# Decoder layer on eight cores: the opening reordered, the squares of its first norm moved to GpSimd

## The chip, the cores and the metric

The kernel runs on the 8 cores of one Trainium2 chip. Each core computes 128 of the 1024 tokens of one decoder layer (it also computes the 128 tokens ahead of its own as far as attention and convolution need them). No core sends anything to another. The metric is the device time in microseconds of the slowest core, as the median of several runs.

The engines are named as in the profile: PE is TensorE's products, PEld its weight loads, DVE is VectorE, ACT ScalarE, POOL GpSimd, SP SyncE, which here only issues DMAs.

## The reference

```python
x = x + 0.5 * swiglu_ffn(rms_norm(x, ffn1_norm[l]), ffn1_w_gu[l], ffn1_w_down[l])
h = rms_norm(x, mix_norm[l])
q, k, v, c_pre, b_post, u, g_attn, g_conv = split_cols(h @ w_in[l], IN_WIDTHS)
attn = sliding_window_gqa(q, k, v, positions, rel_bias, sinks[l])
conv = b_post * short_conv(c_pre * u, conv_w[l])
merged = jax.nn.sigmoid(g_attn) * attn + jax.nn.sigmoid(g_conv) * conv
x = x + merged @ w_out[l]
x = x + memory_cross_attention(rms_norm(x, xattn_norm[l]), rms_norm(mem, mem_norm[l]), ...)
x = x + 0.5 * swiglu_ffn(rms_norm(x, ffn2_norm[l]), ffn2_w_gu[l], ffn2_w_down[l])
return rms_norm(x, final_norm)
```

`rms_norm` divides by the root of the mean square over 1024 channels; `swiglu_ffn` is `(silu(gate) * up) @ w_down` with 2816 inner channels. All is float32. The change concerns the first line.

## The kernel before

The weights come as one stream of blocks, 128 partitions by 1024 float32 (512 KB), in the order of use (`stream`). A float32 product is made of three faster ones. ACT rounds a block to float32r (the high part, line 873), DVE subtracts to get the remainder (the low part, line 1149), the activations hT are split in the same way, and PE adds high x high, high x low and low x high (`three`, lines 485 to 487). Six split blocks fit into `wsp` and eight raw ones into `raw`. SP fetches a block as soon as the low part of the block eight places earlier is made.

The first norm is folded in: hT holds x transposed times the norm's gains, and the reciprocal root `rstd` of each token scales gate and up after the product, at silu (line 937) and at the product with up (line 1308). So the first products need no norm, but the first silu does.

The opening is written out by hand on each engine. Step ("gu", 0, 0), the gates and ups of the first 256 inner channels, uses blocks 0 to 3. These and the transposed x come as eight slices of 384 KB: slice kt has channels 128 kt to 128 kt + 127 of x for 256 tokens (`early`) and half a block of weights (`early_half`). For each slice ACT makes hT's high part (line 882) and the half block's (line 914), DVE the low parts (lines 1161 and 1200), and PE six products, three for each of two tiles of 128 tokens. Step ("gu", 0, 1) uses blocks 4 to 7, whole. After it PE transposes the first activations (`turn_act`, line 554), which need silu and so `rstd`.

`rstd` comes from x by tokens, `xs`, 1 MB that SP fetches behind block 7: ACT squares and sums one tile (line 918), DVE the other (`square_halo`, line 1226), ACT takes the root (line 922) and DVE the reciprocal (line 1168). The residual adds to `xs` at the end of this FFN.

Between the low parts DVE works on the positions for the attention bias. `split_positions` (lines 1218 to 1221) waits for their DMA (`ipos`, 193.5 KB, issued by POOL at line 414 once the second halves of two blocks are rounded) and lies between the low parts of blocks 5, 6 and 7:

```python
e.wait_ge(pos_in, 16)
step(e.tensor_scalar(ihigh[:, :], ipos[:, :], 16, None, ALU.arith_shift_right),
     e.tensor_scalar(ilow[:, :], ipos[:, :], POS_HIGH - 1, None, ALU.bitwise_and))
keep(SPLIT + 1)
```

`keep(n)` makes the parts of all blocks below n that are not made yet. Ahead of everything PE makes 15 products of ones (line 643) to be warm.

Of the kernel before, what the change touches and what calls it, by code (L numbers as in the profile page):

```python
# [14 lines left out]
P = 128  # L15
D, S, F, M = 1024, 1024, 2816, 256
# [24 lines left out]
WARM_UP = 15  # L41
# [105 lines left out]
def build(nc, x, mem, memT, weights, consts, places, final_gain, out):  # L147
    with ExitStack() as ctx:
# [70 lines left out]
        first_in = [sem(f"first_in{kt}") for kt in range(DT)]  # L219
        half_high, half_low = sem("half_high"), sem("half_low")  # L220
# [12 lines left out]
        squared, halo_squared = sem("squared"), sem("halo_squared")  # L233
# [41 lines left out]
        px = pt  # L275
        first = begin[:, :].rearrange("p (k n) -> p k n", k=DT)
# [90 lines left out]
        @block.sync  # L367
        def _(sp):
            def fetch(k):

                if k >= RAW:
                    n = RING[k - RAW]
                    if n in WHOLE:
                        sp.wait_ge(block_done, n + 1)
                    else:
                        sp.wait_ge(*lows(n))
                sp.dma_start(raw[:, k % RAW:k % RAW + 1, :], laid(RING[k], 1)).then_inc(raw_in[k % RAW], 16)

            def fetch_ahead(k):
                sp.wait_ge(block_done, END[("mk", 5)])  # L380
                n = 2 * AHEAD_PAIRS[k]
                sp.dma_start(ahead[:, 2 * k:2 * k + 2, :], laid(n, 2)
                             ).then_inc(ahead_in[k], 16)

            for kt in range(DT):
                sp.dma_start(first[:, kt, :], weights[kt * P * SLICE:(kt + 1) * P * SLICE].rearrange("(p n) -> p n", p=P)  # L386
                             ).then_inc(first_in[kt], 16)
            for k, n in enumerate(RING):
                fetch(k)
                if n == RAW - 1:  # L390
                    sp.dma_start(xs[:, :, :], x).then_inc(x_in, 16)
                if n in AHEAD_AT:
                    fetch_ahead(AHEAD_AT.index(n))
            sp.wait_ge(scaled_out[0], 1)
            sp.dma_start(out[:, hs(0)], result[:, hs(0)]).then_inc(out_done, 16)
            sp.wait_ge(out_done, 32)

        @block.gpsimd
        def _(pool):
# [6 lines left out]

            pool.memset(ident[:, :], 0.0).then_inc(made_consts, 1)
# [5 lines left out]
            pool.wait_ge(high_made, 2)  # L413
# [68 lines left out]
        def _(pe):  # L482
# [11 lines left out]

            def rows(step, blocks, outs, tokens, source, norm=None, in_the_middle=None):

                for b in blocks:
                    n = block_at(step, b)
                    if n >= HALVED:
                        pe.wait_ge(*lows(n))  # L500
                    for k in range(2):
                        kt = 2 * b + k
                        if n < HALVED:
                            pe.wait_ge(*((half_low, n + 1), lows(n))[k])
# [25 lines left out]
            def gate_up(f, c, in_second_block):  # L530
                tiles = tiles_of(f)
                if f == 0 and c >= 2:
                    pe.wait_ge(act_made, per_tile(f, c - 1 - (c == 2), 1))
                if f == 1 and c >= 2:
                    pe.wait_ge(act_made, per_tile(f, c - 2, 0))
                order = [(c, b) for b in range(4)]
                if f == 1 and c < 2:
                    order = ([(0, 0), (0, 1), (1, 0), (0, 2), (0, 3)], [(1, 1), (1, 2), (1, 3)])[c]
                for d, b in order:
                    rows(("gu", f, d), (b,), [gu_bank(f, d, i) for i in range(len(tiles))],  # L540
                         [tok(t) for t in tiles], hT, norm=3 * f if d == 0 else None,
                         in_the_middle=in_second_block if (d, b) == (0, 1) else None)

# [317 lines left out]
        def _(e):  # L861
# [47 lines left out]
            e.wait_ge(const_in, 16)  # L909
            for kt in range(2 * HALVED):  # L910
                n, k = divmod(kt, 2)
                e.wait_ge(first_in[kt], 16)
                high(0, kt, early(kt))
                e.activation(wsp[:, n, 0, hs(k)], early_half(n, k), ACT.Copy).then_inc((half_high, high_made)[k], 1)
            emitted = HALVED
# [6 lines left out]
            e.activation(rstd[:, 0, 0:2], ss[:, 0:2], ACT.Sqrt, bias=epst[:, 0:1], scale=1.0 / D).then_inc(rooted, 1)  # L922

            def ffn(f):
# [7 lines left out]
                for c in range(CHUNKS):  # L932
# [8 lines left out]
                    if f == 0 and c == MEM_AT:  # L941
                        e.wait_ge(mem_in, 32)
                        square_root((0, 1), 4, memtok, 1)
# [20 lines left out]
            square_root((0, 1), 1, xs, 3)  # L964
# [104 lines left out]
            square_root((1,), 2, xs, 5)  # L1069
# [51 lines left out]
            square_root((1,), 3, xs, 6)  # L1121
            ffn(1)

            for half in range(2):
                e.wait_ge(x_added, ADDED[3] + half + 1)
                e.wait_ge(squared, 7 + half)
                e.activation(junk[:, hs(half)], xs[:, 1, hs(half)], ACT.Square, accum_out=ss[:, half:half + 1]
                             ).then_inc(squared, 1)
            e.wait_ge(squared, 9)
# [9 lines left out]
        def _(e):  # L1139
# [62 lines left out]
            emitted = HALVED  # L1202
# [20 lines left out]

            def square_halo():
                e.wait_ge(x_in, 16)
                e.scalar_tensor_tensor(out=sil[:, :, :, :].rearrange("p a b n -> p (a b n)"), in0=xs[:, 0, :], scalar=1.0,
                                       in1=xs[:, 0, :], op0=ALU.mult, op1=ALU.mult, accum_out=ss[:, 0:1]
                                       ).then_inc(halo_squared, 1)
                reciprocal(0, (0, 1), 1)
                keep(SPLIT + 3)  # L1230
# [103 lines left out]
            square_halo()  # L1334
            e.wait_ge(made_consts, 3)
            e.wait_ge(x_in, 16)
# [5 lines left out]
            e.wait_ge(half_summed, 1)  # L1342
            add_residual(0, 0, 0.5)
# [152 lines left out]
            e.wait_ge(squared, 8)  # L1496
# [118 lines left out]
```

## Time and profile before

| | us |
|---|---|
| median of 3 runs (lowest to highest) | 500.58 (500.31 to 500.87) |
| profiled execution, slowest core (6), first to last instruction | 498.1 |
| all cores of it | 495.3 to 498.1 |
| busy in that span: PE, DVE, ACT, POOL | 484.8, 350.5, 314.8, 41.3 |

The profile is of one execution; what lies around its span is not itemised in it, and the median of the runs is 2.5 us above the span. A row's time is from the start of the span of its core. "Idle before" is the time for which the engine stood ahead of a row, with what released it. A product is shown with its whole passage through PE (0.39 us); one starts every 0.23 us.

### The profile page before, as it was taken

The page shows a single profiled execution, that of the slowest core. Times are in us where ns is not written, and L with a number is a line of the kernel's source. Part 1 is how long each engine was busy: PE and PEld are TensorE (multiplying, and loading weights), DVE is VectorE, ACT ScalarE, POOL GpSimd, SP SyncE. Part 2 cuts the span into 40 slices and gives each one's busy share as a digit, 9 for nine tenths or more (in the row PEclk, how much of TensorE's full clock was granted, in tenths as well). Part 3 has the DMA queues.
Part 4 walks back from the last instruction along what each step waited for, and adds up shares of the span by engine and source line. Part 5 has one row for each costly group of instructions (what it writes and reads, how often), then busy time and mean ns, then how long its engine had stood idle before and what let it go on. Part 6 is the DMA issues. An engine that isn't in the chain of part 4 may idle for free.

```text
span 498.1 us, 8487 instructions; the slowest of 8 cores (495.3 to 498.1 us)
## 1 busy us (share of the span) xinstructions
PE 484.8 (97%) x2680; PEld 409.9 (82%) x2680; DVE 350.5 (70%) x447; ACT 314.8 (63%) x452; POOL 41.3 (8%) x75
## 2 busy tenths in 40 slices
PE   7999999999999999999999999999999999999994
PEld 6778888888888888988999888988888868888883
DVE  3679764765977567664335978986933979998893
ACT  4676344437545434584257898768764899888773
POOL 0203210110110000011121001200001000000001
PEclk9999999999999999999999999999999999999999
DMA  7996998645645755539486998999899999988951
GB/s 218 326 339 197 268 334 288 197 141 215 230 131 192 250 155 217 178 113 309 168 249 207 299 321 284 276 345 346 237 332 340 335 309 335 321 287 236 320 206 42
DMA packets 34874, 125.67 MB, mean 252 GB/s; under 512 B 4176, under 2 KB 4304, under 8 KB 34448
## 3 DMA queue, kind: packets, MB, share of 16 engines
q1 hardware_dynamic: 31632, 114.57, 69.1%
q0 software_dynamic: 2912, 10.23, 7.7%
q8 instruction: 23, 0.38, 0.3%
q10 hardware_dynamic: 288, 0.34, 0.2%
q14 instruction: 19, 0.16, 0.1%
HBM read 124.53 MB, written 0.59 MB: 251 GB/s over the span
## 4 chain that ended last, share of the span: by engine, by line
PE 92%; DMA 3%; ACT 1%; issue 1%; DVE 1%; SPq 1%; ACTq 0%; DVEq 0%
PE bank L485 26%; PE bank L487 26%; PE bank L486 25%; PE bank L526 6%; DMA raw<-in_weights 3%; PE bank L554 2%; PE bank L716 1%; PE bank L592 1%; SPq L386 1%; PE bank L702 1%; PE bank L610 1%; PE bank L691 1%; PE bank L821 1%; PE bank L802 1%; ACT wsp L873 1%
## 5 line engine op out<-in xcount | busy, mean ns | idle before, releaser
L873 ACT ACTIVATE wsp<-raw 128x1024 fp32r<-128x1024 f32 x188 | 196.3, 1059 | 94.5 <-PE bank L487 78.1
L1149 DVE TENSOR_TENSOR wsp<-raw,wsp 128x1024 fp32r<-128x1024 f32 x188 | 222.0, 1225 | 15.8 <-ACT wsp L873 14.7
L485 PE MATMUL bank<-wsp,hT 128*128 128x512 f32 x376 | 149.1, 397 | 4.1 <-DVE wsp L1200 2.2
L487 PE MATMUL bank<-wsp,hT 128*128 128x512 f32 x376 | 146.7, 390 | 0.0
L486 PE MATMUL bank<-wsp,hT 128*128 128x512 f32 x376 | 146.4, 389 | 0.0
L485 PEld LDWEIGHTS bank<-wsp,hT 128*128 128x128 f32 x376 | 70.6, 188 | 20.3 <-issue 6.6
L487 PEld LDWEIGHTS bank<-wsp,hT 128*128 128x128 f32 x376 | 70.6, 188 | 15.1
L486 PEld LDWEIGHTS bank<-wsp,hT 128*128 128x128 f32 x376 | 70.7, 188 | 13.8
L485 PE MATMUL bank<-wsp,actT 128*128 128x512 f32 x132 | 53.4, 404 | 0.0
L487 PE MATMUL bank<-wsp,actT 128*128 128x512 f32 x132 | 51.6, 391 | 0.0
L486 PE MATMUL bank<-wsp,actT 128*128 128x512 f32 x132 | 51.4, 390 | 0.0
L1308 DVE SCALAR_TENSOR_TENSOR act<-bank,rstd,sil 128x256 f32<-128x256 f32 x33 | 14.9, 479 | 26.8 <-ACT sil L937 26.0
L526 PE MATMUL bank<-hF,raw 128*128 128x130 f32 x256 | 30.0, 275 | 0.0
L526 PEld LDWEIGHTS bank<-hF,raw 128*128 128x128 f32 x256 | 29.2, 190 | 0.1
L487 PEld LDWEIGHTS bank<-wsp,actT 128*128 128x128 f32 x132 | 24.8, 188 | 5.5
L486 PEld LDWEIGHTS bank<-wsp,actT 128*128 128x128 f32 x132 | 24.9, 188 | 4.7
L485 PEld LDWEIGHTS bank<-wsp,actT 128*128 128x128 f32 x132 | 24.8, 188 | 4.5
L937 ACT ACTIVATE sil<-bank,rstd 128x256 f32<-128x256 f32 x33 | 14.4, 471 | 15.4 <-PE bank L487 15.3
L1262 DVE SCALAR_TENSOR_TENSOR hot<-rep,held,inrange 128x1024 bf16<-128x1024 bf16 x8 | 10.3, 1283 | 18.6 <-PE bank L592 18.5
L403 POOL DMA_DIRECT2D rep<-rel_dram x32 | 15.8, 500 | 81.5 <-DVE hot L1262 78.0
L485 PE MATMUL bank<-memhT,wsp 128*128 128x256 f32 x64 | 18.5, 289 | 0.0
L486 PE MATMUL bank<-memhT,wsp 128*128 128x256 f32 x64 | 18.1, 283 | 0.0
(187 smaller groups left out, 516.7 us busy)
## 6 DMA issues: line engine op xcount, KB each, us to landing
raw<-in_weights SPq DMA_DIRECT2D x204, 512.0 KB, 8.0
begin<-in_weights SPq DMA_DIRECT2D x8, 384.0 KB, 8.9
ahead<-in_weights SPq DMA_DIRECT2D x3, 1024.0 KB, 12.1
rep<-rel_dram POOLq DMA_DIRECT2D x32, 64.0 KB, 5.6
xs<-in_x SPq DMA_DIRECT2D x1, 1024.0 KB, 20.1
begin<-in_mem POOLq DMA_DIRECT2D x1, 1024.0 KB, 11.6
begin<-in_memT POOLq DMA_DIRECT2D x1, 1024.0 KB, 16.3
ahead_bias<-in_weights POOLq DMA_DIRECT2D x1, 1024.0 KB, 13.1
```

Source lines behind the costliest of these rows:

```text
L386: sp.dma_start(first[:, kt, :], weights[kt * P * SLICE:(kt + 1) * P * SLICE].rearrange("(p n) -> p n", p=P)).then_inc(first_in[kt], 16)
L403: pool.dma_start(rep[32 * g:32 * g + 32, r % 2, :], bass.AP(rel_dram, (g * KEYS // 4 + r * KPR) * P, [[0, 32], [1, KPR * P]])).then_inc(re ...
L485: pe.matmul(o, lhs[0], rhs[0], start=start, stop=False)
L486: pe.matmul(o, lhs[0], rhs[1], start=False, stop=False)
L487: return pe.matmul(o, lhs[1], rhs[0], start=False, stop=stop)
L526: ins = pe.matmul(o[:, 0:CONV_TOK], come(block)[:, kt * P:(kt + 1) * P], hF[:, kt, :], start=kt == 0, stop=kt == DT - 1)
L554: ins = pe.transpose(turn_bank(f)[:, k * W + i * P:k * W + (i + 1) * P], act[:, c % 2, i, k * P:(k + 1) * P], ident[:, :])
L873: e.activation(wsp[:, slot(n), 0, :], come(n), ACT.Copy).then_inc(high_made, 1)
L937: e.activation(sil[:, c % 2, i, :], gu_bank(f, c, i)[:, 0:FC], ACT.Silu, scale=rstd[:, 3 if f else 0, t:t + 1]).then_inc(silu_done, 1)
L1149: e.tensor_tensor(wsp[:, slot(n), 1, :], come(n), wsp[:, slot(n), 0, :].bitcast(F32), ALU.subtract).then_inc(low_made, 1)
L1262: e.scalar_tensor_tensor(out=hot[:, :, :].rearrange("p k q -> p (k q)"), in0=rep[:, r % 2, :], scalar=lim[:, 1:2], in1=inrange[:, :], op0= ...
L1308: e.scalar_tensor_tensor(out=act[:, c % 2, i, :], in0=gu_bank(f, c, i)[:, FC:], scalar=rstd[:, 3 if f else 0, t:t + 1], in1=sil[:, c % 2, ...
```

## The change

- For the eight slices ACT rounds the weights first and hT second, DVE makes the weights' low part first and hT's second, and PE (`halves`) starts the high x high products of both tiles when the high parts are there, then high x low, then low x high, each behind its own wait. There are as many products as before.
- Block 4 is fetched as two DMAs of half its columns, and rounded, split and multiplied by halves.
- Warm-up has 12 products instead of 15.
- The sums of squares for the first norm come from x transposed. POOL squares each slice's x and adds the squares up over the slices (8 products and 7 additions of 128x256, in `result`), and PE sums over the partitions with two products with a column of ones (`sum_squares`), ahead of block 5. ACT takes the root from PSUM. The two squares from `xs` on ACT and DVE go.
- POOL issues the positions' DMA behind the squares, and once the second halves of four blocks are rounded.
- SP fetches `xs` behind block 44 instead of block 7. DVE waits for it at the residual.

```diff
-WARM_UP = 15
+WARM_UP = 12
+HALVED_TOO = 4
+X_AFTER = 44
...
@@ SP
+                if RING[k] == HALVED_TOO:
+                    sp.dma_start(raw[:, k:k + 1, hs(0)], laid(RING[k], 1)[:, :, hs(0)]).then_inc(first_half_in, 16)
+                    sp.dma_start(raw[:, k:k + 1, hs(1)], laid(RING[k], 1)[:, :, hs(1)]).then_inc(raw_in[k], 16)
...
-                if n == RAW - 1:
+                if n == X_AFTER:
                     sp.dma_start(xs[:, :, :], x).then_inc(x_in, 16)
...
@@ POOL
+            def square_slice(kt):
+                pool.wait_ge(first_in[kt], 16)
+                if kt == 0:
+                    pool.tensor_tensor(sums_of_squares, early(0), early(0), ALU.mult).then_inc(x_squares, 1)
+                    return
+                pool.tensor_tensor(square_of[kt % 2], early(kt), early(kt), ALU.mult).then_inc(x_squares, 1)
+                pool.wait_ge(x_squares, 2 * kt)
+                pool.tensor_tensor(sums_of_squares, sums_of_squares, square_of[kt % 2], ALU.add).then_inc(x_squares, 1)
...
-            pool.wait_ge(high_made, 2)
+            for kt in range(DT):
+                square_slice(kt)
+            pool.wait_ge(high_made, HALVED_TOO)
             pool.dma_start(ipos[:, :], places).then_inc(pos_in, 16)
...
@@ PE
+            def halves(n, b, outs, tokens, source):
+                for k in range(2):
+                    kt = 2 * b + k
+                    high, low = parts(n, k * HALF, (k + 1) * HALF)
+                    pe.wait_ge(*((half_high, n + 1), (high_made, n + 1))[k])
+                    if n < HALVED:
+                        pe.wait_ge(h_high, channel(0, kt))
+                    for o, cols in zip(outs, tokens):
+                        pe.matmul(o, source[:, 0, kt, cols], high, start=kt == 0, stop=False)
+                    pe.wait_ge(*((half_low, n + 1), (low_made, n + 1))[k])
+                    for o, cols in zip(outs, tokens):
+                        pe.matmul(o, source[:, 0, kt, cols], low, start=False, stop=False)
+                    if n < HALVED:
+                        pe.wait_ge(h_low, channel(0, kt))
+                    for o, cols in zip(outs, tokens):
+                        ins = pe.matmul(o, source[:, 1, kt, cols], high, start=False, stop=kt == DT - 1)
+                return ins
...
+            def sum_squares():
+                pe.wait_ge(x_squares, 2 * DT - 1)
+                for t in range(2):
+                    ins = pe.matmul(bank[7][:, t:t + 1], sums_of_squares[:, tok(t)], ones[:, 0:1], start=True, stop=True)
+                ins.then_inc(x_summed, 1)
...
@@ ACT
-                high(0, kt, early(kt))
                 e.activation(wsp[:, n, 0, hs(k)], early_half(n, k), ACT.Copy).then_inc((half_high, high_made)[k], 1)
+                if kt == 0:
+                    e.wait_ge(const_in, 16)
+                high(0, kt, early(kt))
...
-            e.wait_ge(x_in, 16)
-            e.activation(junk[:, :], xs[:, 1, :], ACT.Square, accum_out=ss[:, 1:2]).then_inc(squared, 1)
-            e.wait_ge(squared, 1)
-            e.wait_ge(halo_squared, 1)
+            e.wait_ge(x_summed, 1)
...
@@ DVE
-                low(0, kt, early(kt))
                 e.wait_ge((half_high, high_made)[k], n + 1)
                 e.tensor_tensor(wsp[:, n, 1, hs(k)], early_half(n, k), wsp[:, n, 0, hs(k)].bitcast(F32), ALU.subtract
                                 ).then_inc((half_low, low_made)[k], 1)
+                low(0, kt, early(kt))
...
             split_positions()
-            square_halo()
+            reciprocal(0, (0, 1), 1)
```

How the order changes on POOL, at the start of its program. Before, the positions' DMA stands first:

```order
L410 AFFINE_SELECT ident<-ident 128x128 [waits made_consts]
L414 DMA ipos<-in_places 128x387 [waits high_made]
L418 TENSOR_SCALAR tabs<-held 128x64 [waits const_in]
L421 TENSOR_TENSOR tab_rest<-held,tabs 128x64 [waits tab_part]
L418 TENSOR_SCALAR tabs<-tab_rest 128x64 [waits tab_less]
```

Now the squares of slice 0, then a product and an addition for each of the slices 1 to 7 (`result` holds squares and sums; the last two slices are shown), stand ahead of it:

```order
L422 TENSOR_TENSOR result<-begin 128x256 [waits first_in6]
L424 TENSOR_TENSOR result<-result 128x256 [waits x_squares]
L422 TENSOR_TENSOR result<-begin 128x256 [waits first_in7]
L424 TENSOR_TENSOR result<-result 128x256 [waits x_squares]
L435 DMA ipos<-in_places 128x387 [waits high_made]
L439 TENSOR_SCALAR tabs<-held 128x64 [waits const_in]
```

The DMA moved behind fifteen operations. On DVE, from the low parts of block 4 on, the order now is (before, it was the same but for block 4 in one piece, and with the squares of the halo's tile, line 1226, ahead of the reciprocal):

```order
L1257 TENSOR_TENSOR wsp<-raw,wsp 128x512 [waits half_high]
L1257 TENSOR_TENSOR wsp<-raw,wsp 128x512 [waits high_made]
L1201 TENSOR_TENSOR wsp<-raw,wsp 128x1024 [waits high_made]
L1275 TENSOR_SCALAR ihigh<-ipos 128x387 [waits pos_in]
L1276 TENSOR_SCALAR ilow<-ipos 128x387
L1201 TENSOR_TENSOR wsp<-raw,wsp 128x1024 [waits pos_step,high_made]
L1278 CAST fhigh<-ihigh 128x387
L1278 CAST flow<-ilow 128x387
L1201 TENSOR_TENSOR wsp<-raw,wsp 128x1024 [waits pos_step,high_made]
L1220 RECIPROCAL rstd<-rstd 128x2 [waits rooted]
```

The wait for the positions stayed where it was, between the low parts of blocks 5 (third row) and 6.

## Rows read from the trace of the kernel before

**Rows 1.** Cores: span and mean granted TensorE clock.

```profile
core 0: 497.2 us, clock 0.999
...
core 6: 498.1 us, clock 0.999
```

**Rows 2.** Stretches, core 6: length; busy PE, PEld, DVE, ACT, POOL; PEclk, DMA, GB/s.

```profile
24.00:34.50 10.50, 9.16 (x42) 7.43 (x43) 7.88 (x17) 7.11 (x10) 0.00 (x0) 1.00 1.00 349
34.50:60.00 25.50, 25.50 (x116) 21.07 (x115) 22.12 (x31) 14.54 (x19) 7.83 (x15) 1.00 0.79 234
60.00:345.00 285.00, 285.00 (x1764) 246.33 (x1763) 191.00 (x244) 165.38 (x253) 25.04 (x41) 1.00 0.72 236
```

**Rows 3.** Timeline of the opening, core 6: start, duration, engine, line [idle before, releaser].

```profile
20.20 0.39 PE L487 MATMUL bank<-wsp,hT 128*128 128x512 f32 x1
...
24.25 0.47 PE L485 MATMUL bank<-wsp,hT 128*128 128x512 f32 x1 [0.51 <-DVE wsp L1149]
...
28.17 1.06 ACT L918 ACTIVATE junk<-xs 128x1024 bf16<-128x1024 f32 x1 [2.95 <-DMA xs<-in_x]
...
30.84 1.28 ACT L937 ACT_TABLE_LOAD   x1
...
32.27 0.39 PE L487 MATMUL bank<-wsp,hT 128*128 128x512 f32 x1
...
33.74 0.63 PE L554 MATMUL bank<-ident,act 128*128 128x128 f32 x4 [1.08 <-DVE act L1308]
```

**Rows 4.** Timeline, ACT and DVE on slices and block 5, core 6.

```profile
7.87 0.51 ACT L882 ACTIVATE hT<-begin,held 128x256 fp32r<-128x256 f32 x1 [0.51 <-DMA begin<-in_weights]
...
16.75 0.51 ACT L882 ACTIVATE hT<-begin,held 128x256 fp32r<-128x256 f32 x1 [1.20 <-DMA begin<-in_weights]
...
17.89 0.69 DVE L1200 TENSOR_TENSOR wsp<-begin,wsp 128x512 fp32r<-128x512 f32 x1
...
21.72 2.25 ACT L873 ACTIVATE wsp<-raw 128x1024 fp32r<-128x1024 f32 x2 [2.42 <-DMA raw<-in_weights]
```

**Rows 5.** Timeline, two-input operations of POOL, and DVE's remainders beside them.

```profile
242.12 0.42 POOL L450 TENSOR_TENSOR cuv<-cuw 128x130 f32<-128x130 f32 x1 [13.84 <-ACT cuw L1020]
...
299.83 1.28 POOL L458 TENSOR_TENSOR att<-att,ktok 128x512 f32<-128x512 f32 x1 [25.54 <-ACT ktok L1013]
311.50 2.31 POOL L458 TENSOR_TENSOR att<-att,ktok 128x512 f32<-128x512 f32 x1 [10.38 <-ACT ktok L1013]
...
309.16 6.86 DVE L1149 TENSOR_TENSOR wsp<-raw,wsp 128x1024 fp32r<-128x1024 f32 x5
...
44.05 4.62 DVE L1149 TENSOR_TENSOR wsp<-raw,wsp 128x1024 fp32r<-128x1024 f32 x4
```

**Rows 6.** The positions: timeline, landings (core 6, core 7), and another POOL issue.

```profile
12.90 0.71 POOL L414 DMA_DIRECT2D ipos<-in_places  x1 [11.00 <-ACT wsp L914]
...
24.03 0.35 DVE L1218 TENSOR_SCALAR ihigh<-ipos 128x387 int32<-128x387 int32 x1
...
24.82 1.23 DVE L1149 TENSOR_TENSOR wsp<-raw,wsp 128x1024 fp32r<-128x1024 f32 x1 [0.17 <-DVE ilow L1219]
...
26.76 1.23 DVE L1149 TENSOR_TENSOR wsp<-raw,wsp 128x1024 fp32r<-128x1024 f32 x1 [0.17 <-DVE flow L1221]
...
DMA to landing us min/median/max: 8.6/8.6/8.6
...
DMA to landing us min/median/max: 7.2/7.2/7.2
...
rel_dram<-near POOLq DMA_DIRECT2D x1, 64.0 KB, 3.6
```

**Rows 7.** Chain of waits, two small products on PE (four passes).

```profile
225.70 0.44 PE bank L600 x4
```

**Rows 8.** Stretches at the end of PE's work, core 7, columns as in rows 2.

```profile
488.00:491.50 3.50, 1.49 (x7) 0.91 (x5) 2.14 (x4) 1.64 (x5) 1.26 (x1) 1.00 0.00 0
491.50:493.00 1.50, 0.00 (x0) 0.00 (x0) 0.65 (x2) 0.83 (x2) 0.00 (x0) 0.68 0.00 0
```

More of the change, by code:

```diff
@@ L219, in build @@
         first_in = [sem(f"first_in{kt}") for kt in range(DT)]
+        first_half_in = sem("first_half_in")
         half_high, half_low = sem("half_high"), sem("half_low")
@@ L275, in build @@
         px = pt
+        sums_of_squares = result[:, 0:2 * P]
+        square_of = [result[:, (1 + n) * 2 * P:(2 + n) * 2 * P] for n in range(2)]
         first = begin[:, :].rearrange("p (k n) -> p k n", k=DT)
@@ L498, in rows @@
                     n = block_at(step, b)
-                    if n >= HALVED:
-                        pe.wait_ge(*lows(n))
+                    if n <= HALVED_TOO:
+                        ins = halves(n, b, outs, tokens, source)
+                        ins.then_inc(block_done, 1)
+                        continue
+                    pe.wait_ge(*lows(n))
                     for k in range(2):
                         kt = 2 * b + k
-                        if n < HALVED:
-                            pe.wait_ge(*((half_low, n + 1), lows(n))[k])
                         if norm is not None:
@@ L539, in gate_up @@
                 for d, b in order:
+                    if (f, d, b) == (0, 1, 1):
+                        sum_squares()
                     rows(("gu", f, d), (b,), [gu_bank(f, d, i) for i in range(len(tiles))],
@@ L912, in _ @@
                 e.wait_ge(first_in[kt], 16)
+                e.activation(wsp[:, n, 0, hs(k)], early_half(n, k), ACT.Copy).then_inc((half_high, high_made)[k], 1)
+                if kt == 0:
+                    e.wait_ge(const_in, 16)
                 high(0, kt, early(kt))
-                e.activation(wsp[:, n, 0, hs(k)], early_half(n, k), ACT.Copy).then_inc((half_high, high_made)[k], 1)
-            emitted = HALVED
+            n = HALVED_TOO
+            for k in range(2):
+                e.wait_ge(*((first_half_in, 16), come_in(n))[k])
+                e.activation(wsp[:, n, 0, hs(k)], come(n)[:, hs(k)], ACT.Copy).then_inc((half_high, high_made)[k], 1)
+            emitted = HALVED_TOO + 1
             keep(RAW)
-            e.wait_ge(x_in, 16)
-            e.activation(junk[:, :], xs[:, 1, :], ACT.Square, accum_out=ss[:, 1:2]).then_inc(squared, 1)
-            e.wait_ge(squared, 1)
-            e.wait_ge(halo_squared, 1)
+            e.wait_ge(x_summed, 1)
             e.wait_ge(eps_made, 1)
-            e.activation(rstd[:, 0, 0:2], ss[:, 0:2], ACT.Sqrt, bias=epst[:, 0:1], scale=1.0 / D).then_inc(rooted, 1)
+            e.activation(rstd[:, 0, 0:2], bank[7][:, 0:2], ACT.Sqrt, bias=epst[:, 0:1], scale=1.0 / D).then_inc(rooted, 1)
             def ffn(f):
@@ L963, in _ @@
             e.wait_ge(x_added, ADDED[1])
-            square_root((0, 1), 1, xs, 3)
+            square_root((0, 1), 1, xs, 2)
             mk_evac(2)
@@ L1068, in _ @@
             high_turned(2, 3, x_bank(3))
-            square_root((1,), 2, xs, 5)
+            square_root((1,), 2, xs, 4)
             def xq_evac(c):
@@ L1120, in _ @@
                     high_turned(3, p, x_bank(p))
-            square_root((1,), 3, xs, 6)
+            square_root((1,), 3, xs, 5)
             ffn(1)
@@ L1125, in _ @@
                 e.wait_ge(x_added, ADDED[3] + half + 1)
-                e.wait_ge(squared, 7 + half)
+                e.wait_ge(squared, 6 + half)
                 e.activation(junk[:, hs(half)], xs[:, 1, hs(half)], ACT.Square, accum_out=ss[:, half:half + 1]
                              ).then_inc(squared, 1)
-            e.wait_ge(squared, 9)
+            e.wait_ge(squared, 8)
             e.wait_ge(half_squares, 1)
@@ L1201, in _ @@
                                 ).then_inc((half_low, low_made)[k], 1)
-            emitted = HALVED
+                low(0, kt, early(kt))
+            n = HALVED_TOO
+            for k in range(2):
+                e.wait_ge((half_high, high_made)[k], n + 1)
+                e.tensor_tensor(wsp[:, n, 1, hs(k)], come(n)[:, hs(k)], wsp[:, n, 0, hs(k)].bitcast(F32), ALU.subtract
+                                ).then_inc((half_low, low_made)[k], 1)
+            emitted = HALVED_TOO + 1
             keep(SPLIT)
@@ L1222, in split_positions @@
                 keep(SPLIT + 2)
[L1224 to L1230, printed above, removed]
             def distances():
@@ L1342, in _ @@
             e.wait_ge(half_summed, 1)
+            e.wait_ge(x_in, 16)
             add_residual(0, 0, 0.5)
```

12 lines of the change are left out of this document (6 added, 6 removed).

## The prediction

> **What bounds the kernel now.** I read the cores first: core 6 ends last, 0.9 us behind core 0, so I follow core 6 and check the others at the end [rows 1]. Then the table of stretches [rows 2]: from 34.5 to 345 us TensorE (PE) is busy for the whole of every stretch, while in the opening it is not (9.16 of 10.50 us between 24 and 34.5), and the DMA engines are then busy all the time. So what is won or lost before 34.5 us is handed on to the end, and only the opening has to be costed. The rows around it [rows 3] show where PE waits: 0.51 us ahead of block 5, whose first product starts at 24.25, and 1.08 us ahead of the first transposes at 33.74, which needed the first norm. That norm came late because ScalarE (ACT) stood 2.95 us for the token-wise x, and then loaded a table. From 24.25 to 32.27 lie 35 steps of products: 0.229 us each, so 1.37 us for a slice or half block (6 products) and 2.75 for a block.
>
> **First halves first, shorter warm-up.** In the program of before, slice 0 needs both roundings and both remainders ahead of its first product. Now the first pair needs the two roundings alone, and the remainders of VectorE (DVE) may follow each 2 products (0.46 us) later. Warm-up loses 3 of 15 products. That could bring the first product forward by up to about 1.2 us (a DVE row of 0.69 [rows 4] and one of 0.5 leave its path). It is worth that only while DVE keeps up, and that is what the next part changes. Block 4 by halves lets PE begin on it when half has been rounded, under the same condition. The two halves move the same bytes and make the same 12 products: no other cost.
>
> **Squares on GpSimd (POOL).** Fifteen two-input operations of 128x256 float32 enter POOL during the opening. No such row stands undisturbed in the trace. 128x130 takes 0.42 and 128x512 takes 1.28 [rows 5], so 2.25 ns per column and 0.70 us for 256, of which 0.58 is the columns. The same rows show that POOL and DVE hold each other up. The second 128x512 product takes 2.31 instead of 1.28: it starts at 311.50 inside a series of DVE remainders with both inputs in SBUF. And that series of five takes 6.86, where four take 4.62 elsewhere, so five would take 5.78 and a bit: about 1.0 us went to the one POOL operation. So each keeps the other off while it streams. What it streams: DVE 1.23 for 1024 columns less 0.69 for 512 [rows 4, 6] is 1.05 ns per column, so 0.54 for a half block's remainder and 0.27 for one of x.
>
> A slice then costs this shared resource 2 x 0.58 + 0.54 + 0.27 = 1.97 us. Slices land 1.48 apart (7.87 to 16.75 is six of them [rows 4]), PE wants one each 1.37. So from slice 1 on the resource is what ends last: 7.87 + 7 x 1.97 = 21.7; the squares are complete at about 21.8, and the last remainder lets PE finish block 3 at about 22.7 (before: 20.20 + 0.23 = 20.4). Block 4 follows at once, to 25.5. Bounds: if neither held up the other, POOL alone would need 2 x 0.70 and some 0.2 of waits between, 1.6 per slice, so 19.7, and PE would end block 3 at about 19.4. If the hindrance is complete, from start to end of each operation, see the last rival.
>
> By the Trainium skill (SBUF — State Buffer, "Who interferes with whom") a DVE operation with two inputs in SBUF and a GpSimd operation that reads SBUF exclude each other, and the first to start blocks the other for its whole instruction; with whole durations the sum would be 3.7 us more than mine (rival 4). The 1.0 us that the five remainders lost, against 1.28 for the operation, speaks for the streaming part alone, and I take that.
>
> **The sum on PE.** Two small products with 128 columns each as weights: nearest row, two such products with a wider result, 0.44 us [rows 7]; it lies on PE's path, ahead of block 5. It waits for the squares (21.8), long made. So block 5 runs from 25.9 to 28.7. Its own data landed by 21.72 even before [rows 4], and now nothing is in front of it: no wait.
>
> **Positions later.** Their DMA stands behind the fifteen operations on POOL's queue, so it is issued at 21.8 instead of 12.90. It took 8.6 us to land on core 6 and 7.2 on core 7 (the least of the eight) [rows 6]. The weights' queue keeps the DMA engines full at 24 to 34.5 as it did then [rows 2], so I take 8.6: landed at 30.4. DVE waits for it **ahead of** block 6's remainder; behind it stand blocks 6, 7, the reciprocal of the norm and block 8. From the first operation on positions (24.03) to the remainder is 0.79, the remainder 1.23 [rows 6], and 0.1 and 0.15 go to the two signals: block 6 can start at 30.4 + 2.3 = 32.7. PE is through block 5 at 28.7 and waits 4.0 us. Lower bound of the landing: 3.6, the row of the same queue with 64 KB at a time when the DMA engines had little to do [rows 6].
>
> **The norm.** x by tokens (1 MB) is gone from the opening, as are its two squares on ACT and DVE. Blocks 6 and 7 end on PE at 32.7 + 5.5 = 38.2. The remainder of block 7 follows that of block 6 by 1.94 (24.82 to 26.76 [rows 6]) and ends at 31.3 + 1.94 + 1.23 = 34.5, the reciprocal at 34.7; from the table load to the transposes took 2.9 (30.84 to 33.74 [rows 3]): ready at 37.6, no wait. So the stall of 1.08 goes, and that of 4.0 takes its place.
>
> **x behind block 44.** 1 MB goes to the middle of the first FFN. There DMA is 0.72 busy and PE never idle [rows 2]; the residual wants x only after the last chunk. Nothing; if that cover were gone, a block would come 3 us late once.
>
> **Sum.** Transposes at 38.2 against 33.74: +4.4 us (core 6), handed on by the busy stretch. The span goes from 498.1 to 502.5. The median of the runs, 500.58, lies 2.5 above the span for what is around it, so I forecast **505.0 us**. Core 0 starts 0.9 lower and would have to lose that much more to end last; nothing in the sum says so. A difference under 0.2% (1.0 us) counts as none.
>
> **Rivals.**
> 1. *Positions late, but no hindrance* (0.15). Squares at 19.7, landed at 28.3, block 6 at 30.6, transposes at 36.1: +2.3, so 502.9. For it: spans on POOL are rough. Against it: the 6.86.
> 2. *Hindrance, but positions land quickly* (0.12). Landed at 21.8 + 3.6 = 25.4, remainder ready at 27.7, no wait; transposes at 28.7 + 5.5 = 34.2: +0.4, so 501.0, mostly no change. For it: the 3.6 row, and a queue of its own. By the Trainium skill (DMA: Bandwidth & Descriptors, "Anatomy of one DMA — SWDGE (gpsimd) path") such a transfer takes about 2.0 us and its bytes at 436 GB/s, an estimate of 2.5 us for these. Against it: eight cores with 7.2 to 8.6, in a stretch as full as this one.
> 3. *Neither* (0.18), the other side. Block 5 starts at 23.3, as soon as its remainder is made, positions land at 23.3, blocks 6 and 7 run without a wait to 31.5, and the transposes start there: 2.2 us earlier, so 498.4, **faster**. It decides when positions land before about 24 and PE ends block 3 before 20. For it: each part removes a wait that the PE rows show. Against it: both rows above.
> 4. *Hindrance for whole operations* (0.03). A slice costs 2 x 0.70 + 0.69 + 0.42 (DVE's 0.69 less 0.27 for 256 columns) = 2.51; 7.87 + 17.6 = 25.4, 3.7 later than 21.7, so 508.7. Against it: the 1.0 us.
>
> Rival 4 is the rule of the Trainium skill that stands under the squares, taken to the letter.
>
> **How the numbers follow.** My forecast has the remaining 0.52. Its own range is 503.5 (positions in 7.2 us) to 507.5, since a PE wait of 4 us may cost the clock too. On core 7 PE had been busy for only 1.49 us of 488 to 491.5, the end of its work, and over 491.5 to 493 the granted clock was 0.68 on the mean, partly at its lower level of 1.2 GHz [rows 8]. One block at that level would take 2.75 more. The range for 8 times in 10 reaches down through rivals 1 and 2 to the edge of rival 3: 498.5 to 507.5. Faster 0.17 (rival 3 but a hundredth), same 0.09 (that and two thirds of rival 2), slower 0.74.
>
> **What would show it.** Right: POOL's squares end near 21.8 and many take over 0.8; DVE's remainders in the opening take longer than 0.69 on the mean; PE's longest wait is one of 3 to 5 us ahead of block 6, for the remainder, which stands behind the first operation on positions; no wait ahead of the first transposes. Wrong: positions land within 5 us of their issue, or the squares end before 20, or block 3 ends on PE before 20.4.

## The result, and the profile after

The changed kernel takes 504.78 us (median of 6 runs, 504.54 to 506.71), the kernel before 500.73 beside it: the medians lie 4.05 us apart. The ratio is 1.0085, 95% interval [1.0062, 1.0107], which makes 4.3 us; 505.0 was forecast. Executions in which the cores of a whole die ran at a lower clock are left out of every ratio. The profiled execution's slowest core has a span of 503.0 us.

The cores do not lose alike. The view of the cores (span and mean granted TensorE clock) shows two groups in this execution:

```profile
core 0: 503.0 us, clock 0.993
core 1: 499.7 us, clock 0.997
core 2: 502.7 us, clock 0.994
core 3: 499.6 us, clock 0.997
...
core 6: 503.0 us, clock 0.994
core 7: 499.2 us, clock 0.998
```

Cores 0, 2 and 6 end last and have the lowest clock; cores 4 and 5 (500.8 and 500.7) belong with the other three. Before, all spans lay between 495.3 and 498.1 at 0.996 or more.

**The slices.** The groups of core 0 up to 24 us (busy us, mean ns of one, idle before) answer to the DVE row of [rows 4]:

```profile
L1251 DVE TENSOR_TENSOR wsp<-begin,wsp 128x512 fp32r<-128x512 f32 x8 | 8.0, 996 | 7.2 <-ACT wsp L962 7.2
L424 POOL TENSOR_TENSOR result<-result 128x256 f32<-128x256 f32 x7 | 7.2, 1031 | 1.0
L1213 DVE SCALAR_TENSOR_TENSOR hT<-begin,held,hT 128x256 fp32r<-128x256 f32 x8 | 7.2, 898 | 0.0
L422 POOL TENSOR_TENSOR result<-begin 128x256 f32<-128x256 f32 x7 | 5.4, 767 | 1.9 <-DMA begin<-in_weights 1.9
```

A half block's remainder takes 1.00 us on the mean and one of x 0.90; before they took 0.71 and 0.48 on core 6, eight of each up to 24 us. The timeline of core 0 shows how they alternate:

```profile
14.57 0.80 POOL L422 TENSOR_TENSOR result<-begin 128x256 f32<-128x256 f32 x1
14.81 1.10 DVE L1251 TENSOR_TENSOR wsp<-begin,wsp 128x512 fp32r<-128x512 f32 x1
...
15.51 1.00 POOL L424 TENSOR_TENSOR result<-result 128x256 f32<-128x256 f32 x1
...
15.84 0.96 DVE L1213 SCALAR_TENSOR_TENSOR hT<-begin,held,hT 128x256 fp32r<-128x256 f32 x1
...
16.47 0.79 POOL L422 TENSOR_TENSOR result<-begin 128x256 f32<-128x256 f32 x1
...
16.94 0.70 PE L532 MATMUL bank<-wsp,hT 128*128 128x512 f32 x2 [0.18 <-DVE hT L1213]
...
21.21 1.00 POOL L424 TENSOR_TENSOR result<-result 128x256 f32<-128x256 f32 x1
```

From one L422 to the next is 1.90 us, whatever the landings do, and PE now waits for DVE once per slice. The two engines take turns: in these rows, behind the product on POOL that ends at 15.37, the half block's remainder ends 0.54 us later, the addition 0.60 behind that, the remainder of x 0.29, and the next product 0.46. The last addition ends at 22.21, 5.2 us behind ACT's first look at the last slice (16.97).

**The positions.** The same timeline, further on; it answers to [rows 3] and [rows 6]:

```profile
22.15 0.73 POOL L435 DMA_DIRECT2D ipos<-in_places  x1
...
25.93 0.50 PE L591 MATMUL bank<-ones,result 128*128 128x1 f32 x4
...
28.93 0.39 PE L508 MATMUL bank<-wsp,hT 128*128 128x512 f32 x1
...
29.96 0.36 DVE L1275 TENSOR_SCALAR ihigh<-ipos 128x387 int32<-128x387 int32 x1 [4.94 <-DMA ipos<-in_places]
...
30.76 1.23 DVE L1201 TENSOR_TENSOR wsp<-raw,wsp 128x1024 fp32r<-128x1024 f32 x1 [0.17 <-DVE ilow L1276]
...
32.13 0.77 PE L506 MATMUL bank<-wsp,hT 128*128 128x512 f32 x1 [2.82 <-DVE wsp L1201]
32.70 0.63 PE L507 MATMUL bank<-wsp,hT 128*128 128x512 f32 x1
33.12 0.63 PE L508 MATMUL bank<-wsp,hT 128*128 128x512 f32 x1
...
39.26 0.60 PE L604 MATMUL bank<-ident,act 128*128 128x128 f32 x4
```

The chain to read: GpSimd issues at 22.15, DVE stands idle for 4.94 us until the DMA has landed, makes block 6's remainder, and PE has waited 2.82 us for that (2.26 to 3.26 on the eight cores). Then a second loss: block 6's first products start 0.43 us apart, where 0.23 is usual. The stretches (length, PE busy, granted clock, DMA share, GB/s) show why, on core 0:

```profile
core 0 of [0, 1, 2, 3, 4, 5, 6, 7], span 503.0 us
...
29.00:32.00 3.00, 0.31 (x2) 1.00 0.65 250
32.00:36.00 4.00, 3.87 (x10) 0.57 0.73 163
```

On core 1, with a wait of 2.33, the same stretches have a clock of 1.00 throughout. From block 6's start to the first transposes is 7.13 us on core 0 and 5.57 on core 1 (30.41 to 35.98): the clock cost 1.56. The transposes start at 39.0 to 39.4 on cores 0, 2 and 6 and at 35.6 to 37.1 on the others, against 31.3 to 33.7 before. From there to the end of the span is 463.7 us on core 0, before 464.4 on core 6: all of the loss is made in the opening.

### The profile page after: what moved, and what is told of

It reads as the page before. It is cut to its first block, busy times and chain, and to the rows that moved or that the text cites. A ratio compares the mean times of both kernels' runs of the same rounds, so it can differ in the third digit from the quotient of the medians.

```text
span 503.0 us, 8530 instructions; the slowest of 8 cores (499.2 to 503.0 us)
## 1 busy us (share of the span) xinstructions
PE 487.8 (97%) x2678; PEld 409.8 (81%) x2678; DVE 354.3 (70%) x446; ACT 313.8 (62%) x451; POOL 54.3 (11%) x90
## 4 chain that ended last, share of the span: by engine, by line
PE 90%; DMA 3%; POOL 2%; issue 1%; ACT 1%; DVE 1%; SPq 0%; POOLq 0%; ACTq 0%; DVEq 0%
PE bank L506 26%; PE bank L508 25%; PE bank L507 25%; PE bank L567 6%; DMA ipos<-in_places 2%; PE bank L604 1%; DMA begin<-in_weights 1%; PE bank L766 1%; POOL result L424 1%; PE bank L642 1%; POOL result L422 1%; PE bank L752 1%; PE bank L660 1%; PE bank L741 1%; PE bank L871 1%
## 5 line engine op out<-in xcount | busy, mean ns | idle before, releaser
L1201 DVE TENSOR_TENSOR wsp<-raw,wsp 128x1024 fp32r<-128x1024 f32 x187 | 221.0, 1226 | 15.4 <-ACT wsp L923 14.2
L506 PE MATMUL bank<-wsp,hT 128*128 128x512 f32 x356 | 141.9, 399 | 3.8 <-DVE wsp L1201 3.8
L508 PE MATMUL bank<-wsp,hT 128*128 128x512 f32 x356 | 139.4, 392 | 0.0
L507 PE MATMUL bank<-wsp,hT 128*128 128x512 f32 x356 | 139.2, 391 | 0.0
L506 PEld LDWEIGHTS bank<-wsp,hT 128*128 128x128 f32 x356 | 67.3, 189 | 18.2 <-issue 5.0
L508 PEld LDWEIGHTS bank<-wsp,hT 128*128 128x128 f32 x356 | 67.2, 189 | 14.5
L507 PEld LDWEIGHTS bank<-wsp,hT 128*128 128x128 f32 x356 | 67.4, 189 | 13.2
L1357 DVE SCALAR_TENSOR_TENSOR act<-bank,rstd,sil 128x256 f32<-128x256 f32 x33 | 14.9, 480 | 28.9 <-ACT sil L989 28.7
L567 PEld LDWEIGHTS bank<-hF,raw 128*128 128x128 f32 x256 | 29.2, 190 | 0.1
```

Source lines behind the costliest of these rows:

```text
L506: pe.matmul(o, lhs[0], rhs[0], start=start, stop=False)
L507: pe.matmul(o, lhs[0], rhs[1], start=False, stop=False)
L508: return pe.matmul(o, lhs[1], rhs[0], start=False, stop=stop)
L567: ins = pe.matmul(o[:, 0:CONV_TOK], come(block)[:, kt * P:(kt + 1) * P], hF[:, kt, :], start=kt == 0, stop=kt == DT - 1)
L1201: e.tensor_tensor(wsp[:, slot(n), 1, :], come(n), wsp[:, slot(n), 0, :].bitcast(F32), ALU.subtract).then_inc(low_made, 1)
L1357: e.scalar_tensor_tensor(out=act[:, c % 2, i, :], in0=gu_bank(f, c, i)[:, FC:], scalar=rstd[:, 3 if f else 0, t:t + 1], in1=sil[:, c % 2, ...
```

## The experiments

Every kernel here computes the full reference. Ratios are to the kernel before on the same chip, with 95% intervals; experiments 1 to 4 ran on one chip, 5 to 8 on a second, 9 and 10 on a third.

### 1. Positions issued by SyncE

```diff
                 fetch(k)
+                if n == 5:
+                    sp.dma_start(ipos[:, :], places).then_inc(pos_in, 16)
...
-            pool.wait_ge(high_made, HALVED_TOO)
-            pool.dma_start(ipos[:, :], places).then_inc(pos_in, 16)
```

> The changed kernel with one edit: the DMA of the positions is issued by SyncE behind the weights of block 5, and no longer by GpSimd behind its fifteen operations; the squares stay on GpSimd. My theory (what costs is that VectorE's first operation on the positions stands ahead of blocks 6 and 7, and waits until they land): they are issued before the squares end, land by about 24, PE has no wait over 1 us ahead of block 6 and its granted clock stays at 1.00 behind block 5, and the first transposes start at about 29.2 + 5.6 = 34.8 on every core, where the changed kernel has 35.8 to 37.1 on five cores and 39.0 to 39.4 on cores 0, 2 and 6. The time is 39.3 - 34.8 = 4.5 us less than that of the changed kernel: 500.3 (499.5 to 501.5), within 0.2% of the kernel before. Rival (the squares on GpSimd are the cost, by holding up VectorE and with it blocks 0 to 3; the positions are only where it shows): at least 503.

Measured: 499.93 us, ratio 1.0010 [0.9994, 1.0025]. On core 0 DVE comes to the positions at 24.12 and finds them landed; no core has a wait over 0.4 ahead of block 6. The transposes start at 32.7 to 34.3 (34.8 expected). My theory held, the rival fell.

### 2. The same DMA, DVE's work on it later

```diff
                     if f == 0 and c == 0:
+                        split_positions()
                         distances()
...
-            split_positions()
+            keep(SPLIT + 2)
             reciprocal(0, (0, 1), 1)
```

> The changed kernel with one edit: the DMA of the positions stays where it is, behind the squares on GpSimd's queue, but VectorE's operations on them move from ahead of the remainder of block 6 to just ahead of the distances, behind the first remainders of the activations. My theory (the order on VectorE turns a late landing into a wait of PE): the positions land at about 30 as before, PE has no wait over 1 us ahead of block 6, the first transposes start at about 34.8, and the time is 500.3 (499.5 to 501.5). Rival (it is the transfer itself, 193.5 KB beside the weights of blocks 6 and 7, that makes them late): the wait ahead of block 6 stays at 2 us or more and the time over 503.

Measured: 499.91 us, ratio 1.0006 [0.9992, 1.0019]. DVE on core 0 now reaches the positions at 28.63, and waits for nothing:

```profile
27.70 1.01 DVE L1357 SCALAR_TENSOR_TENSOR act<-bank,rstd,sil 128x256 f32<-128x256 f32 x2 [0.56 <-ACT sil L989]
28.63 0.35 DVE L1275 TENSOR_SCALAR ihigh<-ipos 128x387 int32<-128x387 int32 x1
```

The edit puts the positions behind the first activations themselves (L1357). The transfer is still late: it lands at 27.2 to 29.1 on the eight cores, in the changed kernel at 27.8 to 29.9. The time is that of experiment 1. So it is the place of the waiting instruction on DVE that costs, not the transfer.

### 3. The wait filled with products

```diff
+                    if (f, d, b) == (0, 1, 2):
+                        for _ in range(8):
+                            pe.matmul(bank[6][:, 0:P], ones[:, :], ones[:, :], start=True, stop=True)
```

> The changed kernel with eight products of the warm-up's kind (128x128 float32, into a bank that nothing else uses yet) between block 5 and block 6, so that PE works through most of its wait there; nothing else changes, the wait for the positions stays. My theory (cores 0, 2 and 6 end last, at 503 us against 499.2 to 500.8 on the other five, because their granted clock falls to 0.50 behind a wait of 2.8 to 3.3 us, and 8 products of block 6 then start 0.43 us apart instead of 0.23): no core shows a granted clock under 1.00 at 30 to 38 us, all transposes start before 38, no core's span is over 501.5, and the time is 503.0 (502 to 503.6), 1.5 to 2.5 us less than the changed kernel. Rival (these three cores are late only because their positions land later, the clock costs nothing that is not made up): 504.8 as before.

Measured: 503.01 us, ratio 1.0063 [1.0038, 1.0089]; no span over 501.4 in the profiled execution, transposes at 35.1 to 37.6. On core 3, the slowest, PE's timeline reads:

```profile
28.91 1.95 PE L585 MATMUL bank<-ones 128*128 128x128 f32 x16
32.03 0.47 PE L506 MATMUL bank<-wsp,hT 128*128 128x512 f32 x1 [1.17 <-DVE wsp L1204]
32.34 0.39 PE L507 MATMUL bank<-wsp,hT 128*128 128x512 f32 x1
32.56 0.40 PE L508 MATMUL bank<-wsp,hT 128*128 128x512 f32 x1
```

Block 6 starts as late as on core 0 of the changed kernel, but its products follow at 0.23 and the granted clock of 32 to 36 us is 1.00. The intervals of the two ratios overlap, so the time alone does not settle it; the rows do: the wait and the clock are two costs. The other executions agree: in each of the six of the changed kernel three to eight cores have a mean granted clock of 0.995 or less, in the five compared of this kernel none has. By the two ratios the clock's share is about 1 us of the time.

### 4. Squares on ScalarE, sums on GpSimd

```diff
-                pool.wait_ge(first_in[kt], 16)
...
-                pool.tensor_tensor(square_of[kt % 2], early(kt), early(kt), ALU.mult).then_inc(x_squares, 1)
...
-                pool.tensor_tensor(sums_of_squares, sums_of_squares, square_of[kt % 2], ALU.add).then_inc(x_squares, 1)
+                pool.wait_ge(act_squares, kt + 1)
...
+                pool.tensor_tensor(sums_of_squares, sums_of_squares, square_of[kt], ALU.add).then_inc(x_squares, 1)
...
                 high(0, kt, early(kt))
+                e.activation(square_of[kt], early(kt), ACT.Square).then_inc(act_squares, 1)
```

> The changed kernel with the eight multiplications moved from GpSimd to ScalarE (one Square of 128x256 behind each rounding of a slice); GpSimd keeps the seven additions, and the positions behind them. My theory (a slice cost 1.90 us because GpSimd's two operations and VectorE's two hold each other up): without the multiplication a slice costs some 1.39 us by the same sum, which is less than the 1.48 at which slices land, so the squares end at about 18.5 to 19.5 instead of 22.2, block 3 on PE about 2 us earlier, VectorE's half remainders take 0.9 or less on the mean instead of 1.10; positions are issued about 3 us earlier, land at about 27, block 6 starts about 3 us earlier, behind a wait of still 2 to 3 us on PE. Time 501.5 (500 to 503, by whether the clock falls). Rival (GpSimd is slow by itself, and VectorE waits for the slices): half remainders stay at 1.1 and the time over 503.5.

Measured: 501.98 us, ratio 1.0050 [1.0035, 1.0065]. On core 0 half remainders take 0.73 on the mean and the squares end at 19.1. DVE starts on the positions at 26.08, and PE waits 1.5 to 3.0 us ahead of block 6. The theory held for time and place. One thing did not go as I thought: which cores lose the clock. From block 6's start to the transposes it is 7.1 to 7.2 us on cores 1, 3, 4 and 5, which had waited 1.94 to 2.82, and 5.5 to 5.6 on the other four, which had waited 1.50 to 3.02. PE on core 1, and its stretches:

```profile
29.07 0.47 PE L503 MATMUL bank<-wsp,hT 128*128 128x512 f32 x1 [1.94 <-DVE wsp L1199]
29.37 0.53 PE L504 MATMUL bank<-wsp,hT 128*128 128x512 f32 x1
29.70 0.63 PE L505 MATMUL bank<-wsp,hT 128*128 128x512 f32 x1
...
29.00:33.00 4.00, 3.93 (x10) 0.57 0.91 293
```

And on core 6:

```profile
28.18 0.47 PE L503 MATMUL bank<-wsp,hT 128*128 128x512 f32 x1 [3.02 <-DVE wsp L1199]
28.48 0.40 PE L504 MATMUL bank<-wsp,hT 128*128 128x512 f32 x1
...
29.00:33.00 4.00, 4.00 (x19) 1.00 0.95 301
```

### 5. Both costs gone

The edits of 2 and 4 together.

> The edits of the second and the fourth experiment together: squares on ScalarE, only the additions on GpSimd, and VectorE's operations on the positions behind the first activations' remainders. My theory (the change's idea is worth time once its two costs, the hindrance and the late positions, are gone): block 5 ends at about 25.6 as in the fourth experiment, its wait of 2.55 (core 0) goes and no other takes its place, so the first transposes start at about 33.8 - 2.5 = 31.3 on all cores, where the slowest cores of the kernel before have 33.7. Time 2.4 us less than the kernel before measured beside it, ratio 0.995 (0.993 to 0.998). Rival (something else holds the blocks 6 and 7 at the old place, their landing or the norm on ScalarE): a wait of over 1 us on PE ahead of block 6 or of the transposes, ratio 0.999 to 1.002.

Measured: 498.88 us, ratio 0.9994 [0.9985, 1.0003]. My theory fell in its size. No core's PE waits over 0.3 us behind 14 us, and the transposes start at 30.7 to 32.6; but that is no single 31.3. I had taken core 0 of experiment 4, whose first slice ACT could round at 4.68; here it is 6.33 on core 0, and 4.50 to 6.33 over the eight. Nor do the slowest cores of before always stand at 33.7. Over the executions compared, the mean of the eight spans falls from 496.46 to 496.05, the slowest core's from 497.34 (498.1 in the profile of before) to 497.21. The rival's wait did not come either, though the ratio lies in its range.

### 6. x fetched early, nothing waiting for it

```diff
-X_AFTER = 44
+X_AFTER = 7
```

> The kernel of the fifth experiment with x by tokens fetched behind block 7, where the kernel before has it, instead of behind block 44. Nothing of the opening reads it there. My theory (moving x is worth something only where the transfer, 1 MB, stands in the weights' way): PE waits for a remainder of weights ahead of one of blocks 8 to 12, 1 to 3 us in all, and the time is 1 to 2.5 us over that of the fifth experiment. Rival (the weights are far enough ahead of PE there): the same time as the fifth experiment within 0.5 us.

Measured: 500.93 us, ratio 1.0038 [1.0027, 1.0049], 2.0 us over experiment 5. The size was expected, the place only in part. Cores 1, 3, 4 and 5 lose 0.4 to 2.1 us ahead of the first transposes, through ACT. Here is ACT on core 4:

```profile
24.76 0.24 ACT L972 ACTIVATE rstd<-bank,epst 128x2 f32<-128x2 f32 x1
30.09 1.06 ACT L920 ACTIVATE wsp<-raw 128x1024 fp32r<-128x1024 f32 x1 [5.09 <-DMA raw<-in_weights]
31.17 1.28 ACT L987 ACT_TABLE_LOAD   x1
32.46 0.84 ACT L987 ACTIVATE sil<-bank,rstd 128x256 f32<-128x256 f32 x2
```

The norm is known at 25, but the table load and the silu stand behind the rounding of block 8, and block 8 lands behind the megabyte of x. PE's transposes on that core start at 34.20, after a wait of 2.10. Behind the transposes each core loses some 1.4 us more: from there to the end of the span it is 465.6 us on cores 0 and 4, in experiment 5 it is 464.2 on core 0. Waits for remainders, as expected, show 0.5 to 0.7 of that. The rest I did not find; on core 0 all of it is there 28 us behind the transposes.

### 7. Low parts waited for first

```diff
-                    pe.wait_ge(*((half_high, n + 1), (high_made, n + 1))[k])
+                    pe.wait_ge(*((half_low, n + 1), (low_made, n + 1))[k])
...
+                        pe.wait_ge(h_low, channel(0, kt))
                     for o, cols in zip(outs, tokens):
                         pe.matmul(o, source[:, 0, kt, cols], high, start=kt == 0, stop=False)
```

> The kernel of the fifth experiment, but in blocks 0 to 4 PE waits for a half's remainder of weights and of x before its first product, as in the kernel before, instead of only before its second and third. My theory (multiplying the high parts first lets PE work 0.5 to 1 us earlier on each slice, and the end of block 3 keeps most of it): PE ends block 3 some 0.5 us later, the time is 0.5 us (0.2 to 1.0) over that of the fifth experiment. Rival (PE has a backlog from the fifth slice on, and no wait, so the order buys nothing): no difference over 0.2 us.

Measured: 499.74 us, ratio 1.0012 [1.0002, 1.0022], 0.9 us over experiment 5. The two intervals just touch, but the transposes agree: they start at 32.6 on the mean of the cores, in experiment 5 at 31.6. High parts first are worth about 0.9 us, once DVE is not held up.

### 8. The halves alone

The changed kernel without GpSimd's squares and PE's sum; positions issued early, x behind block 7, its squares on ACT and DVE:

```diff
-X_AFTER = 44
+X_AFTER = 7
...
-            for kt in range(DT):
-                square_slice(kt)
-            pool.wait_ge(high_made, HALVED_TOO)
+            pool.wait_ge(high_made, 2)
...
-            e.wait_ge(x_summed, 1)
+            e.wait_ge(x_in, 16)
+            e.activation(junk[:, :], xs[:, 1, :], ACT.Square, accum_out=ss[:, 1:2]).then_inc(x_own, 1)
...
-            reciprocal(0, (0, 1), 1)
+            square_halo()
```

> The changed kernel with its first part alone: high parts first, block 4 by halves, twelve products of warm-up; positions are issued early, x by tokens is fetched behind block 7 and squared on ScalarE and VectorE, as in the kernel before. My theory (the halves remove waits of PE of a tenth to half a microsecond, but the first activations wait for x and its squares, whose landing does not move): PE ends block 5 about 0.5 us earlier than in the kernel before and then waits longer for the activations ahead of the first transposes (1.0 to 2.0 us where it was 1.1 to 1.6 on the slowest cores), which start at 33.7 on these again: ratio 1.000 (0.998 to 1.0015). Rival (the halves are worth their time by themselves): transposes at 33.0 or earlier on the slowest cores, ratio under 0.9985.

Measured: 498.94 us, ratio 1.0001 [0.9991, 1.0012]. As expected, the stall moves. ACT and PE on core 4:

```profile
27.76 1.06 ACT L952 ACTIVATE junk<-xs 128x1024 bf16<-128x1024 f32 x1 [2.32 <-DMA xs<-in_x]
...
33.33 0.63 PE L583 MATMUL bank<-ident,act 128*128 128x128 f32 x4 [1.40 <-DVE act L1346]
```

All eight cores now wait 0.8 to 1.6 us for the activations; before it was none to 1.6. On the mean of the cores the transposes start at 32.4 in both kernels.

### 9 and 10. Fifteen and nine products of warm-up

Both are experiment 5 with one number changed.

```diff
-WARM_UP = 12
+WARM_UP = 15
```

> The kernel of the fifth experiment with 15 products of warm-up, as in the kernel before, instead of 12. My theory (in the fifth experiment PE has no wait over 0.6 us behind 12 us and none ahead of the transposes on any core but for 1.0 on core 5 at 9.6; so its time is PE's own work from the first product on, and what moves the first product moves the end): three more products, some 0.43 us each at the pace of the opening, end 0.9 to 1.3 us later on the cores whose first slice lands at 4.5 to 5.0, and 0 to 1 later on the others; the first transposes start 0.5 to 1 later on the mean, ratio to the kernel before 1.0010 (1.0000 to 1.0025), 0.0015 over the fifth experiment. Rival (the landing of the eight slices ends the opening, whatever PE does before): the same as the fifth, 0.9994.

```diff
-WARM_UP = 12
+WARM_UP = 9
```

> The kernel of the fifth experiment with 9 products of warm-up instead of 12. My theory: PE is free at about 5.4 to 5.7 instead of 6.0 to 7.0 and starts slice 0 up to 1.0 us earlier on the cores whose first slice lands at 4.5 to 5.0, but not on those where it lands at 5.8 to 6.3, and these end last; ratio 0.9988 (0.9975 to 0.9998). Rivals: PE now waits ahead of the first product and its granted clock or its pace falls, products of slice 0 start 0.4 apart: 1.000 or over; or the landing decides, 0.9994.

Measured: 499.11 us, ratio 0.9998 [0.9981, 1.0016], and 498.70, ratio 0.9997 [0.9988, 1.0006]. My theory that the first product sets the end fell: it starts at 6.7 to 7.7 with fifteen and 5.7 to 7.5 with nine, yet the transposes start at 30.9 to 33.4 and 31.0 to 32.8. With nine, what PE gains at the start goes into waits for roundings: 0.5 to 1.3 us ahead of later slices on cores 1, 3, 4 and 6, and up to 2.2 us ahead of the very first product on cores 5 and 7 or of both kinds on cores 0 and 2. That fits the rival: the landing of the slices, which none of these edits touches, ends the opening. The profiles of experiments 5, 9 and 10 point the same way, to the first slice above all: on the 12 cores where it has landed by 4.93 the transposes start at 31.2 on the mean (30.7 to 32.2), on the 12 where it lands at 5.33 or later at 32.5 (31.8 to 33.4). It was argued from these rows; a kernel with quicker slices was not tried.

## Why the prediction was right, and where it was not

Four kernels fill the square of the two suspected costs, and three of the four times were forecast, one as the forecast and two as rivals:

| | positions waited for ahead of block 6 | not waited for |
|---|---|---|
| squares on GpSimd | changed kernel 1.0085 (forecast 505.0: 1.009) | experiment 2: 1.0006 (rival 2, 501.0: 1.001) |
| multiplications off GpSimd | experiment 4: 1.0050 (rival 1, 502.9: 1.005) | experiment 5: 0.9994 (rival 3, 498.4: 0.996) |

The wait for the positions, with the lower clock behind it, is the large cost (0.0079 and 0.0056 of the time in the two rows), the squares on GpSimd the small one (0.0035 and 0.0012). Experiment 4 meets the time of rival 1 in part by luck: block 6 starts at 27.9 to 29.1 where the rival has 30.6, and only the lower clock on four cores brings the last transposes to 36.2, where it has 36.1. The rival's own figures, 7.87 + 7 x 1.6, also make 19.1 for the squares and not 19.7, and so 502.3.

- **First halves first.** The first product came forward by 1.4 us on the mean of the cores (6.64 from 8.02; up to 1.2 was allowed). As said, that counts only while DVE keeps up: experiment 7 puts the order alone at 0.9.
- **Squares.** 1.97 us per slice were worked out, 1.90 measured; the end at 21.8, measured 20.5 to 22.2. Of the four turns three are within 0.02 us of their terms (0.54, 0.58, 0.27); the product's is 0.46, not 0.58. By the Trainium skill (SBUF — State Buffer, "SBUF: two separate sides") the first of such a pair blocks the other for its whole instruction. The trace does not go that far: with whole durations a slice would take the 2.51 of rival 4.
- **Sum on PE.** 0.44 expected, 0.36 measured (25.93 to the start of block 5 at 26.29).
- **Positions.** Issue at 21.8 (20.5 to 22.2), landing after 8.6 (7.1 to 8.1), block 6 at 32.7 (30.0 to 32.2). By the Trainium skill (DMA: Bandwidth & Descriptors, "Anatomy of one DMA — SWDGE (gpsimd) path") 2.5 us was the estimate. The trace disagrees on all eight cores, beside the weights' stream.
- **The wait, mis-sized.** 4.0 us on PE were forecast, 2.3 to 3.3 came, and only cores 2 and 6 show the 3 us or more that were named as a sign: the landing was 0.5 to 1.5 us quicker, and on core 0 PE ended block 5 at 29.2, not at 28.7.
- **The clock, mis-sized the other way.** It had no place in the sum, only in the range; on the cores that end last it cost some 1.6 us.
- **505.0 comes close by luck.** On core 6, which the sum follows, the transposes moved by 5.6 us (33.74 to 39.35), not by 4.4. Block 5 ended at 28.8 instead of 27.0 (1.8 later, 1.7 forecast), PE then waited 3.2 us (4.0 forecast), the lower clock added 1.6 (nothing in the sum), and the stall of 1.08 went. Two errors the other way made up for the 1.2 us that this is above 4.4. From the transposes to the end the core now takes 0.7 us less, which nothing in the sum says and no run explains. And the time of a run lies 1.5 to 1.6 us above its slowest span in all six runs, not 2.5: the profiled execution of before was quicker than its median run.
- **No wait ahead of the transposes:** so it was, on all eight cores. **x behind block 44 free:** nothing speaks against it, as from the transposes to the end it is 463.6 to 464.2 us on the eight cores, before 464.0 to 464.8; experiment 6 adds that leaving it behind block 7 would have cost 2.0 us in the new order.
- **Rival 3's price was wrong.** It took 2.2 us off core 6, the slowest of one execution. Experiment 5 has PE where that rival puts it (30.7 to 32.6, 31.5 forecast) and gains 0.1 us of median. Other cores of before had hardly a wait to lose ([rows 3] are core 6 alone; cores 1, 2 and 7 began their transposes at 31.3 to 31.5, after waits of 0.3 us or none), and the cores that end last are among those whose first slice lands late. How much of the remaining difference is that landing stays open.

## What to carry to other kernels

When a DMA is issued later on one queue, look for the first instruction that waits for it and for what stands behind that instruction on its own engine: moving DVE's work on the positions behind the first activations gave back 4.0 of the 4.3 us (by the ratios) and left the transfer late. A saving that is worked out on the slowest core of one execution must be worked out on the others too: where their wait is nothing, the kernel gains only down to them. Price a PE wait with what may follow it: 2.3 to 3.3 us of wait, and on three of the eight cores profiled another 1.6 at the lower clock.

## What the runs showed of the hardware that was not expected

- The granted clock fell behind some waits and not behind others, and the length of the wait does not tell which: in experiment 4 it fell to 0.57 on the mean of the next 4 us behind 1.94 us on core 1, and stayed at 1.00 behind 3.02 us on core 6; in the changed kernel it fell on core 0 behind 2.82 and not on core 5 behind 2.89. On both these cores of experiment 4 PE had been busy throughout 20 to 23 us and on into block 5. What decides was not settled.
- One 128x256 addition per slice on GpSimd, without the multiplication, still took 0.81 to 1.14 us and made the remainders of x 0.66 on the mean (experiment 4, core 0), where the kernel before has 0.48 (core 6).
